# Reordered work, one PSUM bank less, one load queue and two more warm-up products in a decoder step

### What is the reference?

```
def trunk_layer(h, ...):
    proj = rmsnorm(h, norm_mix) @ w_in                   # z, xbc, dt, q, k, v
    y_ssd = ssd_branch(z, xbc, dt, conv_state, ssm_state, ...)   # conv, silu, scan, gate, rmsnorm
    y_att = moba_attention(q, concat(k_past, k), concat(v_past, v))
    h = h + concat([y_ssd, y_att]) @ w_out
    h = h + cross_attend(rmsnorm(h, norm_ca), mem_k, mem_v, w_ca_q, w_ca_o)
    h = h + square(relu(rmsnorm(h, norm_mlp) @ w_up)) @ w_down
y_prompt, y_sample = rmsnorm(h, norm_final)
# prompt memory K/V = rmsnorm(mem_prompt, norm_mem) @ w_ca_kv
# k, v, memory k/v, conv tails and scan states are outputs too
```

### Which lines change?

- WARM goes from 10 to 12.
- The first turns rotate through three banks (2, 3, 6), not four (2, 3, 6, 7).
- In the list: ("ss", "x") ahead of ("memt", 0); ("seg", 1, 3) ahead of ("zsq", 0); ("inv", "ssd") ahead of ("pvown", 0); ("sf",) ahead of the second oz tile.
- The loads of ident, x_sample and norm_mix go out on SyncE's queue and not on ScalarE's. ScalarE no longer computes one square root of eps at its start (which brought in its table).
- The key rows of the three token groups are staged in two buffers, not three.
- Three quarters of the last two activation sums of the up projection are made one tile earlier.

```diff
--- before.py
+++ after.py
@@ -48,7 +48,7 @@
 UP_BANKS = [4, 5, 7]

 UP_BANK = [4, 5, 4, 5] + [7, 4, 5] * 4
-WARM = 10
+WARM = 12

 PV_BANKS = [7, 7, 7, 1]

@@ -146,8 +146,8 @@
     tile("qk", 0, 0)
     item("vec")
     tile("qk", 0, 1)
+    item("ss", "x")
     item("memt", 0)
-    item("ss", "x")
     tile("qk", 1, 0)
     item("memt", 1)
     tile("qk", 1, 1)
@@ -235,8 +235,8 @@
     item("seg", 1, 2)
     item("yo", 1, 1)
     unit("V", 0, 2)
+    item("seg", 1, 3)
     item("zsq", 0)
-    item("seg", 1, 3)
     item("yo", 1, 2)
     item("zsq", 1)
     item("yo", 1, 3)
@@ -247,16 +247,16 @@
     unit("V", 0, 3)
     item("ss", "ssd")
     item("head", "self", 0)
+    item("inv", "ssd")
     item("pvown", 0)
     item("head", "self", 1)
     item("pvout", 0)
-    item("inv", "ssd")
     tile("oz", 0, 0)
     item("probs", 1)
     item("state")
     item("head", "self", 2)
+    item("sf")
     tile("oz", 0, 1)
-    item("sf")
     unit("V", 1, 0)
     item("head", "self", 3)
     tile("oz", 1, 0)
@@ -374,7 +374,7 @@

 TURN_KEYS, EVICTOR, PLACE_OF = [], {}, {}
 TURN_BANK, BEFORE_IN_BANK, LAST_IN_BANK = {}, {}, {}
-BANKS_NOW = [[2, 3, 6, 7]]
+BANKS_NOW = [TURN_BANKS]


 def turn(key, engine=None):
@@ -405,7 +405,7 @@
             IN_UPDATES.extend(LAST_IN_BANK[b] for b in UP_BANKS[:2])
         if s == ("kt", 0, 0, 0):
             BANKS_NOW[0] = FEW_BANKS
-            IN_SCORES.extend(LAST_IN_BANK[b] for b in (6, 7))
+            IN_SCORES.append(LAST_IN_BANK[6])
         if s[0] == "mkt":
             u = ("MK", s[1])
             turn((u, s[2], 0), "act"), turn((u, s[2], 1), "act" if s[1] == 0 else "dve")
@@ -623,7 +623,7 @@
         mx = sb("mx", [P, 2, 8])


-        stage = [sq[:, :, :].rearrange("p s t -> p (s t)")[:, 0:512], ohT[:, :], osb]
+        stage = [sq[:, :, :].rearrange("p s t -> p (s t)")[:, 0:512], ohT[:, :]]
         sqf, accf = (ap[:, :, :].rearrange("p s t -> p (s t)") for ap in (sq, acc))
         sfo = E4[:, :, :].rearrange("p s t -> p (s t)")
         xin = xcf[:, 0:3072].rearrange("p (g n) -> p g n", g=3)
@@ -738,7 +738,7 @@

             if BEFORE_IN_BANK[key]:
                 turned(e, BEFORE_IN_BANK[key])
-            elif bank(key) in UP_BANKS[:2]:
+            elif bank(key) in UP_BANKS:
                 e.wait_ge(up_done, 16)
             if key == AFTER_SCORES:
                 e.wait_ge(scores_used, 2)
@@ -874,11 +874,15 @@
                                      I["state_ssm"][u[1] * GB + b].rearrange("(c p) n -> p c n", p=P))\
                             .then_inc(kv_in[n % 2], 16)

+            sp.dma_start(ident[:, :], I["ident"]).then_inc(ident_in, 16)

             for i in range(2):
                 cols = slice(512 * i, 512 * i + 512)
                 sp.dma_start(xin[:, 0:2, cols], I["x_prompt"].rearrange("(g p) n -> p g n", p=P)[:, :, cols])\
                     .then_inc(x_in[i], 16)
+                sp.dma_start(xin[0:NS, 2, cols], I["x_sample"][:, cols]).then_inc(x_in[i], 16)
+                if i == 0:
+                    sp.dma_start(vec_rows[0:DT, :], I["norm_mix"].rearrange("(r n) -> r n", n=P)).then_inc(mix_in, 16)
             load_block(0)
             for name in ("norm_ca", "norm_mem", "norm_mlp", "ssd_norm", "conv_b", "conv_w"):
                 rows = I[name].rearrange("(r n) -> r n", n=P)
@@ -1064,7 +1068,7 @@
                         off, n = TOKS[g]
                         kd, vd = (O[x][off:off + n] if g < 2 else O["sample" + x[6:]] for x in outs[1])
                         turned(pool, (outs[0][0], g))
-                        store(kd, stage[g][0:n, :] if s[0] == "kvtok" else mstage[0:n, g],
+                        store(kd, stage[g % 2][0:n, :] if s[0] == "kvtok" else mstage[0:n, g],
                               kst_out[g if s[0] == "kvtok" else 3 + g])
                         turned(pool, (outs[0][1], g))
                         store(vd, outs[2][0:n, g, :])
@@ -1190,8 +1194,7 @@
                 if half == 0:
                     pe.wait_ge(qw_made, GB * g + k + 1)
                     if k == 0 and g == 0:
-                        for key in IN_SCORES:
-                            turned(pe, key)
+                        turned(pe, IN_SCORES[0])
                         tile_done(pe, ("qk", 0, 1))
                     elif k == 0:
                         pe.wait_ge(scores_used, 1)
@@ -1698,7 +1701,7 @@
                 return qrep[:, 8 * i:8 * i + 8, :, :].rearrange("p k b e -> p (k b e)"), ps[:, b, :]
             if kind in ("ktok", "mktok"):
                 n = TOKS[key[1]][1]
-                return (stage[key[1]][0:n, :] if kind == "ktok" else mstage[0:n, key[1], :]), ps[0:n, b, :]
+                return (stage[key[1] % 2][0:n, :] if kind == "ktok" else mstage[0:n, key[1], :]), ps[0:n, b, :]
             if kind in ("vtok", "mvtok"):
                 n = TOKS[key[1]][1]
                 return (vtok if kind == "vtok" else memvtok)[0:n, key[1], :], ps[0:n, b, :]
@@ -1760,6 +1763,8 @@
             if isinstance(kind, tuple):
                 e.wait_ge(cv_out, 32)
                 e.wait_ge(sf_out, 32)
+            elif kind == "ktok" and key[1] == 2:
+                e.wait_ge(kst_out[0], 16)
             elif kind == "probs" and key[1] == 1:
                 e.wait_ge(pv_out, key[1])
             elif kind == "probs" and key[1] == 0:
@@ -1903,15 +1908,6 @@
                 if q < 2 and hg + 2 < 4:
                     rhs(q, hg + 2)

-            act.dma_start(ident[:, :], I["ident"]).then_inc(ident_in, 16)
-            for i in range(2):
-                cols = slice(512 * i, 512 * i + 512)
-                act.dma_start(xin[0:NS, 2, cols], I["x_sample"][:, cols]).then_inc(x_in[i], 16)
-                if i == 0:
-                    act.dma_start(vec_rows[0:DT, :], I["norm_mix"].rearrange("(r n) -> r n", n=P)).then_inc(mix_in, 16)
-
-            act.wait_ge(zeros_made, 2)
-            act.activation(small[:, 95:96], eps_t[:, :], ACT.Sqrt)
             for c in range(DT):
                 leave(("x", c))
                 if c:
@@ -1990,6 +1986,7 @@
                 elif s[0] == "zsq":
                     act.wait_ge(y_used, 4 + s[1] + 1)
                     act.wait_ge(kst_out[0], 16)
+                    act.wait_ge(kst_out[2], 16)
                     for c in (2 * s[1], 2 * s[1] + 1):
                         square("ssd", c, z[:, c, :], T)
                         act.activation(z[:, c, :], z[:, c, :], ACT.Copy,
@@ -2201,7 +2198,6 @@
                 if s < 2:
                     dve.wait_ge(pv_ps, s + 1)
                     if s == 0:
-                        dve.wait_ge(kst_out[2], 16)
                         dve.tensor_tensor(osb, ps[:, 7, :], qsf[:, 0:512], ALU.add).then_inc(pv_out, 1)
                     else:
                         dve.wait_ge(kst_out[1], 16)
@@ -2470,13 +2466,15 @@
                     step(activation_sum(1, 0, 3))
                 elif c == 6:
                     dve.wait_ge(hw_done, 16 + 7)
+                    activation_sum(2, 0, 3)
+                    activation_sum(3, 0, 3)
                     step(activation_sum(0, 3, 4))
                 elif c == 7:
                     dve.wait_ge(hw_done, 16 + 8)
                     activation_sum(1, 3, 4).then_inc(hs_made, 1)
                     dve.wait_ge(hs_made, 1)
-                    activation_sum(2, 0, 4)
-                    activation_sum(3, 0, 4).then_inc(hs_made, 1)
+                    activation_sum(2, 3, 4)
+                    activation_sum(3, 3, 4).then_inc(hs_made, 1)

             leave("mix")
             turned(dve, "mix")
```

### What does the profiler show before the change?

How to read it: one execution, slowest core, us unless ns; L and a number is a source line. 1 busy time by engine, 2 the same in 40 slices (tenths; PEclk the granted TensorE clock), 3 DMA queues, 4 the chain that set the end, 5 groups by cost and what they waited for, 6 DMA issues and landing times.

```text
span 651.2 us, 13108 instructions
## 1 busy us (share of the span) xinstructions
PE 631.9 (97%) x4875; PEld 506.3 (78%) x4875; DVE 405.0 (62%) x878; ACT 152.5 (23%) x409; POOL 139.6 (21%) x221
## 2 busy tenths in 40 slices
PE   8999999999999999999999999999999999999995
PEld 6756776677676656557657876899999999999995
DVE  3565576997664666768432346887887874553733
ACT  3110020010212874782202333211111210000001
POOL 6142112210210026151001100434453440000000
PEclk7999999999999998999999999999999999999999
DMA  8798888897841158967786652254554545544401
GB/s 306 235 322 270 291 262 274 262 301 234 243 135 65 66 193 268 308 170 216 208 300 235 234 177 92 89 169 131 156 169 131 179 145 172 184 131 148 168 9 73
DMA packets 98635, 125.75 MB, mean 193 GB/s; under 512 B 6427, under 2 KB 74543, under 8 KB 98578
## 3 DMA queue, kind: packets, MB, share of 16 engines
q1 hardware_dynamic: 92674, 106.61, 50.3%
q0 software_dynamic: 5648, 18.14, 8.9%
q10 hardware_dynamic: 256, 0.20, 0.1%
HBM read 116.63 MB, written 8.31 MB: 192 GB/s over the span
## 4 chain that ended last, share of the span: by engine, by line
PE 77%; DVE 3%; ACT 1%; issue 1%; DVEq 0%; ACTq 0%
PE ps L1600 34%; PE ps L1185 25%; PE ps L1142 4%; PE ps L1252 3%; PE ps L1418 1%; PE ps L1205 1%; PE ps L1364 1%; PE ps L1300 1%; PE ps L1148 1%; PE ps L1294 1%; PE ps L1276 1%; PE ps L1493 1%; PE ps L1408 1%; PE ps L1397 1%; PE ps L1227 1%
## 5 line engine op out<-in xcount | busy, mean ns | idle before, releaser
L1185 PE MATMUL ps<-hw,wring 128*128 128x288 f32 x576 | 150.4, 417 | 0.1
L1185 PEld LDWEIGHTS ps<-hw,wring 128*128 128x128 f32 x576 | 109.7, 194 | 37.6 <-issue 6.9
L2233 DVE STREAM_TRANSPOSE tmp<-big 128x1024 f32<-128x1024 f32 x32 | 37.9, 1222 | 2.5 <-PE ps L1205 2.4
L997 POOL TENSOR_TENSOR acc<-acc,sq 128x288 f32<-128x288 f32 (+1 forms) x35 | 29.4, 840 | 30.8 <-ACT sq L1822 28.7
L2079 DVE COPY tmp<-ps 128x512 f32<-128x512 f32 (+6 forms) x35 | 21.5, 619 | 21.3 <-PE ps L1142 16.0
L1600 PE MATMUL ps<-hw,wring 128*128 128x144 f32 x256 | 34.2, 286 | 0.0
L1600 PE MATMUL ps<-big,wring 128*128 128x144 f32 x256 | 34.0, 286 | 0.0
L1600 PEld LDWEIGHTS ps<-hw,wring 128*128 128x128 f32 x256 | 32.5, 190 | 0.4 <-DVE hw L2083 0.4
L1185 PE MATMUL ps<-big,wring 128*128 128x288 f32 x128 | 32.7, 408 | 0.0
L1185 PE MATMUL ps<-attT,wring 128*128 128x288 f32 x128 | 31.9, 407 | 0.7 <-DVE hT L2128 0.7
L1600 PEld LDWEIGHTS ps<-big,wring 128*128 128x128 f32 x256 | 32.4, 190 | 0.0
(11 more groups left out here) (348 smaller groups left out, 1151.2 us busy)
## 6 DMA issues: line engine op xcount, KB each, us to landing
wring<-in_w_in SPq DMA_DIRECT2D x16, 1024.0 KB, 7.1
wring<-in_w_up SPq DMA_DIRECT2D x16, 1024.0 KB, 5.1
wring<-in_w_down SPq DMA_DIRECT2D x16, 1024.0 KB, 4.7
big<-in_cache_v SPq DMA_DIRECT2D x56, 256.0 KB, 3.7
big<-in_cache_k SPq DMA_DIRECT2D x36, 256.0 KB, 3.6
big<-in_cache_k POOLq DMA_DIRECT2D x28, 256.0 KB, 4.4
wring<-in_w_out SPq DMA_DIRECT2D x6, 1024.0 KB, 5.6
wring<-in_w_ca_kv SPq DMA_DIRECT2D x4, 1024.0 KB, 8.6
```

The costliest lines, as they stand in the source:

```text
L997: pool.tensor_tensor(a, a, sq[:, m % 2, 0:n], ALU.add).then_inc(acc_done, 1)
L1185: last = pe.matmul(ps[:, BANK[key], 0:width], w, rhs, start=(k == 0), stop=(k == K_TILES[kind] - 1))
L2233: dve.transpose(KT_[:, step_ % 2].rearrange("p c (w j) -> p w c j", j=32), src[:, :, :, m, :])\
```

### What were the times without the change?

| what | value |
|---|---|
| profiled execution, its own time / span | 652.83 us / 651.2 us |
| PE busy (matmul) | 631.9 us, 97% |
| PE weight loads (overlap PE) | 506.3 us, 78% |
| DVE busy | 405.0 us, 62% |
| ACT busy | 152.5 us, 23% |
| POOL busy | 139.6 us, 21% |
| mean granted clock | 0.99 |
| DMA | 125.75 MB, mean 193 GB/s |

### What happened to the run time?

New time over old: 1.009, so slower.

The changed kernel takes 658.47 us (median of 5 runs, 657.03 to 659.51) against 652.83 us for the kernel before in the same job. The ratio is 1.009 with a 95% interval of 1.006 to 1.0119, so it is slower by 0.6 to 1.2%. The profiled execution took 659.61 us, with a span of 658.0 us against 651.2 us.

The account below looks back on a forecast made before the run. TensorE, busy for 631.9 of 651.2 us, was taken to bound the kernel. The terms +0.3 +1.9 +0.8 -0.4 = +2.6 us, less half of 2.3, gave +1.5 us: 652.8 us, range 649.6 to 655.8.

Parts of the forecast that it names:

- The step that failed: Across the kernel: earlier activation sums, earlier state store and two-deep staging give nothing, since nothing waits there; no size in the sum.
- The banks: Early transposes: with three PSUM banks and the x norm moved ahead, TensorE waits before second query tile and replicas; 1.9 us lost.
- The early reciprocal: Near 290 us: SSD norm's reciprocal delays the addition making the sampled result, so the transposes reading it wait about 0.8 us.
- The start: First 16.5 us: two more warm-up products keep the clock up, gaining up to 2.3 us, even chance; shared load queue costs 0.3.
- The squares behind the last scan block: Scan: putting its exponentials ahead of the squares gives back about 0.4 us.

### Why was the prediction wrong?

The prediction was 652.8 us, within half a per cent of before, with 655.8 us as its upper end. The kernel took 658.47 us, outside the range on the slower side.

**Main cause.** Three small moves each put a new wait into TensorE, the engine that sets the time: 2.58 us for a store, 1.62 us for the scan state and 1.62 us for the last tile of the residual, 5.8 us in all. With just these three put back the changed kernel took 652.81 us, a ratio to before of 1.0007 (0.9989 to 1.0025).

**The step that failed** was the sentence that the two-deep staging, the earlier state store and the earlier sums "give nothing, since nothing waits there". It holds for gains. It was wrong for losses: each edit makes something wait that did not wait, and the trace of before was not read for that.

- *Staging.* With two buffers, the last key rows need the buffer of the first, and VectorE must wait until these have been stored. In the changed kernel the 256 KB store was issued at 254.92 us and ended 10.45 us later. VectorE copies other turns behind that wait, and TensorE stands for the bank. Behind the wait the clock fell to 0.53 from 267 to 269 us, and the scan work up to the heads took 18.77 us in place of 18.30. With the third buffer alone put back the kernel took 655.08 us, and both losses, 2.80 and 0.47 us, were gone from its trace. The trace of before had the price: the same store took 8.0 us from issue to landing there, and the transposes of the sampled rows began 6.4 us after its issue (262.31 - 255.90).
- *Final state.* Its transposes need two VectorE operations of 1.20 and 1.23 us. Before, a weight tile of 4.0 us stood between and hid them. Put ahead of that tile, the transposes made TensorE stand for 1.62 us. With that alone put back the wait was gone and the kernel took 656.37 us.
- *Activation sums.* Three quarters of two sums moved into the time before the last tile arrives. But VectorE had no idle time there: it went from one tile's update and sums straight to the last tile's update. In the changed kernel that update started at 427.35 us, where the 420.59 us of before plus the 5.18 us that the kernel was late by then gives 425.77 us. These 1.58 us are what TensorE's first up product waited for. With that alone put back the wait was gone and the kernel took 656.83 us. There the sums are hidden behind the products with the earlier sums, as before.

By time alone only the staging is clear of the noise. The intervals of the other two kernels, 1.0031 to 1.0074 and 1.004 to 1.0087, overlap the 1.006 to 1.0119 of the changed kernel. For these two the evidence is that the wait is gone from the trace, and that all three together bring the kernel back to before. The staging put alone into the kernel before cost 2.1 us (654.84 us, ratio 1.0034, 1.0015 to 1.0054), though its one profile has a wait of only 0.63 us.

**The banks: right in mechanism, a little short in size.** The prediction counted 1.9 us for three early banks and the moved norm, in two waits before the second query tile and the query replicas. The trace has two waits of 1.63 us, one before that tile and one before the replicas, while the replicas' own wait of 1.50 us is gone. With the fourth bank put back, together with the three above and the late reciprocal, the stretch from the x norm's product to the memory's shrank from 19.75 to 17.51 us, so 2.24 us.

**The early reciprocal: right in mechanism, a little short in size.** It put 0.8 us on the transposes of the sampled result. They waited 0.89 us, over this stretch the changed kernel fell back by 1.03 us, and 1.06 us came back when the reciprocal was put late again.

**The start: right in direction, short in size.** The prediction gave the clock an even chance of a gain of up to 2.3 us, and added 0.3 us of delay because the loads share one queue. The delay did not come there: in all six kernels with this start TensorE went from the warm-up products to the first transpose without waiting for a load. Behind it the changed kernel waited 0.22 us for the sample rows of x and 0.55 us for the first weight block. The transpose began at 5.56 us in the changed kernel, 5.84 in one other and 6.59 in four, against 6.65 before. The clock gain varied between executions. From 11.9 to 16.5 us the clock was 0.50 before and 0.71 in the changed kernel, whose x norm's product started 1.98 us earlier than before. In the four kernels that undid only later parts it was 1.00, and that product started 3.3 to 3.5 us earlier. In one of these (3.49 us), 2.27 us are the clock over the first weight tile (4.08 us in place of 6.35), 0.78 us its earlier start and 0.44 us the new order of the product. With the three edits, the fourth bank and the late reciprocal put back, what is left of the change took 649.79 us, a ratio of 0.9943 (0.9926 to 0.9961). That is the new start with the x norm's product moved ahead and the squares moved back. The other two move no time in the traces (the order gives back its 0.43 us at once, and the squares are told below), so the gain is put down to the start. No run had the start alone.

**The squares behind the last scan block: nothing, where 0.4 us was taken off.** From the scan sums of the second token group to the first heads, the three kernels with this edit and with three staging buffers took 18.30 us each, exactly as the kernel before did without it. The later squares start a row of GpSimd additions, for whose end TensorE waits 0.69 us at the norm's product. But that is given back at once, as the next transposes had waited 0.66 us for VectorE before.

That the kernel without the three unforeseen waits took 652.81 us, the very number of the prediction, is luck in two ways. The terms' errors cancel: the bank cost 2.24 us and not 1.9, the reciprocal about 1.0 and not 0.8, the squares gave nothing and not 0.4, and the start gave 2 to 3.5 us and not 0.85. And the prediction added 1.5 us to 651.27 us, while the kernel before took 652.83 us in the job of the result. Against before, in its own job, this kernel was 0.07% slower, and 1.5 us would be 0.2%. The main loss is in what the sum left out.

### What carries over to other kernels?

Where an engine is busy for 97% of the span, an edit elsewhere has more to lose than to win: for each moved or merged item, ask what now has to be finished before it, and read in the trace of before how long that took (issue to landing for a transfer, and not its bytes) and how much stood between. A buffer that is shared with an outgoing store is free only when the store has landed, and that was 8.0 to 10.7 us here for 256 KB, with the DMA engines' mean busy share at 0.99 to 1.03. Look also at what comes behind a new wait, since the clock can fall there. When a change holds many small edits, list them all with a sign and a size, and treat "nothing waits there" as a claim about both directions.

### What did the runs show of the hardware that was not expected?

- The same 256 KB store, from GpSimd and with the DMA engines' mean busy share at 0.99 to 1.03 from 251 to 262 us, took 8.0, 8.5 and 8.8 us from issue to landing in three traces, and 10.0 to 10.7 us in five. In the three, GpSimd had stood idle for about 1.8 us just before it issued the store. In the five it had issued bias loads up to 0.1 us before. Whether those loads, queued just ahead, are the cause was not tried.
- A wait of 2.4 to 2.8 us for this store was followed by a lower clock in all three traces that have one. From 267 to 269 us, shortly behind its end, the clock was at 0.50 to 0.53. In the other five traces, with a wait of 0.63 us or none at this place, it was 1.00 there. The scan work up to the heads took 18.77, 18.98 and 19.20 us in the three, and 18.30 us in each of the five.
- The granted clock at the start differs between executions of kernels with the same start. From 11.9 to 16.5 us it was 0.71 and 0.64 in two of them and 1.00 in four, all with twelve warm-up products and no gap behind them. In the first two TensorE had waited 0.55 and 0.96 us for the first weight block just before, and in the four it had not; whether that is the cause was not tried. In the two kernels with ten products and a gap of 0.84 or 1.7 us it was 0.50. Here are the windows of the kernel before, and then of the changed kernel with the third buffer, the late state and the late sums put back:

```profile
11.90:16.50 4.60, 4.60 (x11) 3.31 (x11) 1.55 (x3) 1.49 (x4) 3.73 (x5) 0.50 0.91 344
```

```profile
11.90:16.50 4.60, 4.60 (x21) 3.55 (x21) 1.06 (x4) 2.76 (x5) 3.77 (x5) 1.00 1.02 397
```

- The clock also fell in mid-kernel where no edit is known to cause it: from 245 to 249 us it was 0.57 in the kernel before, 0.70 and 0.71 in two others, and 1.00 in the changed kernel and four more. The 16 products of one weight tile took 5.58 us there before, and 4.05 us in the changed kernel. These 1.5 us make the comparison of the two traces look better for the changed kernel than the edits do. What decides it stays open.
